# Mixture-of-experts stage with the token rows stationary, float32r weights in three terms, and four result rows per token

## What was changed

- Gate, up and down weights of an expert are packed on the host into one array, so that each of 128 partitions reads 24 KB in one piece, in three loads of 1 MB. In the gate/up part, gate and up columns stand side by side in pieces of 256.
- The gate/up projection becomes float32r: the transposed token rows are stationary, the weights are streamed 256 columns at a time, and three products (rounded x rounded, rounded x rest, rest x rounded) are summed: 48 matmuls of 256 columns for a block. The hidden layer then has tokens on partitions, so two more transposes turn it for the down projection, which keeps its 12 matmuls.
- All weights of an expert are split ahead: ScalarE rounds three pieces of 2,048 columns, VectorE takes the rests (GpSimd those of the first expert), for expert e+2 after the blocks of expert e.
- The modulation is applied once to all rows before they are written to DRAM; gathered rows are only split. The routing weight goes on the hidden layer, on VectorE. ScalarE copies the down result out of PSUM, within the next block.
- The indirect DMA writes each result row, without addition, to a row of its own in `rank_rows` (4 x 1,024 rows). After the last block, 32 loads of 512 KB read them back, and for each tile the four rows are summed, multiplied by the gate and added to the shared expert's sum, which is loaded from `base_rows`.

The core of the diff. Of most hunks only the new lines and their surroundings are shown; the lines they replace are in the kernel above.

```diff
             return stack.enter_context(nc.semaphore(name))
-        zn_dram = nc.dram_tensor("zn_rows", [SEQ + P, D], F32, kind="Internal").ap()
-        acc_dram = nc.dram_tensor("acc_rows", [SEQ + P, D], F32, kind="Internal").ap()
+        h2_dram = nc.dram_tensor("h2_rows", [SEQ, D], F32, kind="Internal").ap()
+        base_dram = nc.dram_tensor("base_rows", [SEQ, D], F32, kind="Internal").ap()
+        rank_dram = nc.dram_tensor("rank_rows", [TOPK * SEQ + P, D], F32, kind="Internal").ap()
...
+                sp.dma_start(h2_dram[t * P:(t + 1) * P, :], zst[:, t % 2, :]).then_inc(zn_out[t % 2], 16)
+
+            def expert(e, slot):
+                for n in range(3):
+                    piece = slice(2048 * n, 2048 * (n + 1))
+                    sp.dma_start(raw[slot][:, piece], exp_w[e][:, piece]).then_inc(weights_in[slot], 16)
             sp.wait_ge(proj_done, LT)
...
+            expert(0, 0)
+            expert(1, 1)
+            for t in range(LT):
+                sp.wait_ge(down_used, 2 * t + 2)
+                sp.dma_start(base_dram[t * P:(t + 1) * P, :], z1[:, t, :]).then_inc(acc_out, 16)
+            sp.wait_ge(acc_out, 16 * LT)
+            sp.wait_ge(ids_ready, 1)
+            expert(2, 2)
+            expert(3, 3)
             sp.dma_start(ln2_rows[:, 0, :], ln2_g.partition_broadcast(P)).then_inc(ln2_in, 16)
             sp.dma_start(ln2_rows[:, 1, :], ln2_b.partition_broadcast(P)).then_inc(ln2_in, 16)
...
+
+            def blocks_before(e):
+                return sp.value_load(nb_tab[0:1, bass.ds(E + e, 1)], min_val=1, max_val=BLOCKS)
+
             with sp.Fori(1, E // 4) as g:
                 for s in range(4):
...
+                    sp.wait_ge(edown, blocks_before(4 * (g - 1) + s + 1))
+                    expert(4 * g + s, s)
+            sp.wait_ge(edown, blocks_before(E - 3))
+            for t in range(6):
+                sp.dma_start(zf[t], base_dram[t * P:(t + 1) * P, :]).then_inc(acc_in[t], 16)
+            sp.wait_ge(edown, blocks_before(E - 2))
+            for t in range(6, LT):
+                sp.dma_start(zf[t], base_dram[t * P:(t + 1) * P, :]).then_inc(acc_in[t], 16)
             total = sp.value_load(nb_tab[0:1, 2 * E:2 * E + 1], min_val=1, max_val=BLOCKS)
...
+            sp.wait_ge(gathered, total * 16 + 32)
+            sp.wait_ge(x_lo_ready, total * 2 + 2)
+            sp.wait_ge(scattered, total * 16 + 32)
             for t in range(LT):
...
+                for k in range(TOPK):
+                    a = k * SEQ + t * P
+                    sp.dma_start(ranks[t][:, k, :], rank_dram[a:a + P, :]).then_inc(ranks_in[t], 16)
             for t in range(LT):
                 sp.wait_ge(final_ready, t + 1)
...
+                sp.dma_start(out[0, t * P:(t + 1) * P, :], zf[t]).then_inc(stored, 16)
...
             for i in range(LT):
                 project(i)
+                if i == 0:
+                    pe.wait_ge(diag_ready, 1)
+                    for m in range(2):
+                        if m:
+                            pe.wait_ge(mod_row_ready, 1)
+                        for h in range(2):
+                            mm = nc.tensor.matmul(bank(4 + 3 * h), ones_t, mod_row[:, m, HALVES[h]], start=True, stop=True)
+                        mm.then_inc(mod_row_done, 1)
                 if i >= 1:
...
+            def block(b, s):
+                ups = [v[:, 0:4096].rearrange("p (f k c) -> p f k c", f=2, k=KD) for v in (high[s % 2], low[s])]
+                downs = [v[:, 4096:EW].rearrange("p (k c) -> p k c", k=2) for v in (high[s % 2], low[s])]
+                pe.wait_ge(x_lo_ready, b * 2 + 2)
+                for f in range(2):
+                    for k in range(KD):
+                        for term, (a, w) in enumerate(((x_hi, ups[0]), (x_hi, ups[1]), (x_lo, ups[0]))):
+                            mm = nc.tensor.matmul(bank(f, 256), a[:, k, :], w[:, f, k, :], start=k == 0 and term == 0,
+                                                  stop=k == KD - 1 and term == 2)
+                    mm.then_inc(eup_done, 1)
+                pe.wait_ge(h_ready, b * 2 + 1)
+                nc.tensor.transpose(bank(6, P), hE[:, 0, :], ident).then_inc(hT_done, 1)
+                pe.wait_ge(gathered, b * 16 + 32)
+                turn_rows()
+                pe.wait_ge(h_ready, b * 2 + 2)
+                nc.tensor.transpose(bank(7, P), hE[:, 1, :], ident).then_inc(hT_done, 1)
+                pe.wait_ge(y_ready, b + 1)
+                for k in range(2):
+                    pe.wait_ge(h_lo_ready, b * 2 + k + 1)
+                    for h in range(2):
+                        for term, (a, w) in enumerate(((h_hi, downs[0]), (h_hi, downs[1]), (h_lo, downs[0]))):
+                            mm = nc.tensor.matmul(bank(4 + h), a[:, k, :], w[:, k, HALVES[h]],
+                                                  start=k == 0 and term == 0, stop=k == 1 and term == 2)
+                mm.then_inc(edown, 1)
+
+            def expert(e, s):
+                pe.wait_ge(low_ready, e * 3 + 1)
+                n, before = table(pe, e)
+                with pe.Fori(0, n) as j:
+                    block(before + j, s)
+
             pe.wait_ge(gathered, 16)
...
+            turn_rows()
+            pe.wait_ge(first_low, 3)
             with pe.Fori(0, E // 4) as g:
                 for s in range(4):
...
+                    expert(4 * g + s, s)
         def stage3_scalar(act):
             def keep_turn(i):
                 act.wait_ge(zT_done, i + 1)
...
+                for n in range(2):
+                    ins = nc.scalar.copy(h2T[:, 4 * n:4 * n + 4, i * P:(i + 1) * P],
...
             nc.scalar.activation(score.rearrange("p t e -> p (t e)"), bank(7, LT * E), ACT.Sigmoid).then_inc(score_ready, 1)
             gate(1)
-            def keep_rows():
-                for k in range(4, KD):
...
+                    piece = slice(2048 * n, 2048 * (n + 1))
+                    nc.scalar.copy(high[s % 2][:, piece], raw[s][:, piece]).then_inc(high_ready, 1)
+
+            def round_rows(n):
+                nc.scalar.copy(x_hi[:, 4 * n:4 * n + 4, :], bank(2 + n).rearrange("p (k t) -> p k t", k=4)).then_inc(x_hi_ready, 1)
+
+            def keep_down():
+                for h in range(2):
+                    ins = nc.scalar.copy(ye[:, HALVES[h]], bank(4 + h))
+                ins.then_inc(y_ready, 1)
+
+            act.wait_ge(logitsT_done, 2)
+            act.wait_ge(up_done, 4)
+            act.wait_ge(weights_in[0], 48)
+            round_weights(0, range(3))
+            act.wait_ge(down_done, 2 * LT)
+            act.wait_ge(weights_in[1], 48)
+            round_weights(1, range(3))
             act.wait_ge(ids_ready, 1)
             act.wait_ge(xT_done, 1)
...
+            round_rows(0)
+            round_rows(1)
+            act.wait_ge(down_used, 2 * LT)
+
+            def block(b, s):
+                for f in range(2):
+                    act.wait_ge(eup_done, b * 2 + f + 1)
+                    nc.scalar.activation(silE[:, f, :], bank(f, P), ACT.Silu).then_inc(esil, 1)
+                    if f == 0:
+                        act.wait_ge(scattered, b * 16 + 16)
+                        keep_down()
+                for f in range(2):
+                    act.wait_ge(hT_done, b * 2 + f + 1)
+                    nc.scalar.copy(h_hi[:, f, :], bank(6 + f, P)).then_inc(h_hi_ready, 1)
+                    act.wait_ge(xT_done, b + 2)
+                    round_rows(f)
+
+            def expert(e, s, uses):
+                n, before = table(act, e)
+                with act.Fori(0, n) as j:
+                    block(before + j, s)
+                if uses is None:
+                    return
+                after = act.value_load(nb_tab[0:1, bass.ds(E + e + 1, 1)], min_val=1, max_val=BLOCKS)
+                act.wait_ge(weights_in[(s + 2) % 4], uses * 48)
+                round_weights((s + 2) % 4, (0, 1))
+                act.wait_ge(edown, after)
+                round_weights((s + 2) % 4, (2,))
+
+            with act.Fori(0, E // 4 - 1) as g:
                 for s in range(4):
...
+                    expert(4 * g + s, s, g + 1 if s < 2 else g + 2)
+            for s in range(4):
+                expert(E - 4 + s, s, E // 4 if s < 2 else None)
+            total = act.value_load(nb_tab[0:1, 2 * E:2 * E + 1], min_val=1, max_val=BLOCKS)
+            act.wait_ge(edown, total)
+            act.wait_ge(scattered, total * 16 + 16)
+            keep_down()
...
                         if i >= 2:
                             dve.wait_ge(zn_out[i % 2], 16 * (i // 2))
                             dve.wait_ge(zT_done, i - 1)
-                        nc.vector.tensor_scalar(zst[:, i % 2, :], z, mv[:, i, 0:1], rstd[:, i:i + 1],
-                                                ALU.subtract, ALU.mult).then_inc(zst_ready, 1)
+                        if i == 0:
+                            dve.wait_ge(mod_row_ready, 2)
+                        row = zst[:, i % 2, :]
```

(124 more changed lines are left out.)

213 lines of the change are left out of this document (51 added, 162 removed).

## The program it belongs to

```python
def _modulate(z, shift, scale):
    return _layernorm(z) * (1.0 + scale) + shift

def _post_norm(z, y, gate, g, b):
    return _layernorm(ALPHA * z + gate * y, g, b)

def _swiglu(t, wg, wu, wd):
    return (jax.nn.silu(t @ wg) * (t @ wu)) @ wd

def _moe(h, router_w, router_bias, exp_wg, exp_wu, exp_wd, sh_wg, sh_wu, sh_wd):
    ...
    gates = jnp.einsum('tk,tke->te', w, jax.nn.one_hot(eidx, N_EXPERTS)).astype(t.dtype)
    def add_expert(acc, xs):
        g_e, wg_e, wu_e, wd_e = xs
        return acc + g_e[:, None] * _swiglu(t, wg_e, wu_e, wd_e), None
    out, _ = lax.scan(add_expert, _swiglu(t, sh_wg, sh_wu, sh_wd), (gates.T, exp_wg, exp_wu, exp_wd))

zl = _post_norm(zl, _moe(_modulate(zl, mod_l[3], mod_l[4]), *moe_p), mod_l[5], ln2_g[l], ln2_b[l])
```

## Baseline

| | us |
|---|---|
| median of 3 runs | 1549.4 (1549.0 to 1554.4) |
| the profiled execution, its span | 1550.8 |
| first gate/up matmul of the experts starts at | 884.2 |
| last down matmul of the experts ends at | 1496.4 |
| TensorE busy, whole span | 1423.3 (92%) |
| VectorE / ScalarE / GpSimd busy, whole span | 892.1 / 420.8 / 364.3 |

### Profiler output for the unedited kernel

The page is one execution under the profiler, slowest core; times in us unless marked ns, Lnnn a source line. Parts: engine busy times, 40 slices in busy tenths (PEclk is TensorE's granted clock), DMA queues, the critical chain, the costliest instruction groups (busy, mean ns, idle before and its releaser), DMA issues.

```text
span 1550.8 us, 24970 instructions
## 1 busy us (share of the span) xinstructions
PE 1423.3 (92%) x8773; PEld 1121.5 (72%) x8774; DVE 892.1 (58%) x1783; ACT 420.8 (27%) x844; POOL 364.3 (23%) x515
## 2 busy tenths in 40 slices
PE   4999998999999989999999899999999999999950
PEld 1654457878988878744434588899988989999950
DVE  5238648888788776344518655545454545454446
ACT  0221033334333335211210133313232232232212
POOL 1001036010000100034320033333332333333337
PEclk9999998999999999999999999999999999999985
DMA  9715410000000001340151799959699798885453
GB/s 320 285 55 169 157 45 1 1 1 1 1 1 1 1 1 48 118 181 28 41 203 55 258 295 337 339 112 303 168 345 287 221 291 241 259 251 108 95 138 160
DMA packets 132191, 229.64 MB, mean 148 GB/s; under 512 B 6269, under 2 KB 99830, under 8 KB 132086
## 3 DMA queue, kind: packets, MB, share of 16 engines
q1 hardware_dynamic: 116262, 170.67, 31.7%
q0 software_dynamic: 15872, 58.20, 15.9%
HBM read 187.96 MB, written 42.47 MB: 149 GB/s over the span
## 4 chain that ended last, share of the span: by engine, by line
PE 59%; DMA 21%; DVE 10%; issue 3%; POOL 2%; DVEq 1%; ACT 1%; SPq 1%; POOLq 0%; ACTq 0%
DMA acc_rows<-arena,id_out 19%; PE psum L633 9%; PE psum L1285 6%; PE psum L524 6%; PE psum L1134 5%; PE psum L644 4%; PE psum L548 4%; PE psum L1177 3%; PE psum L1122 3%; PE psum L1265 2%; PE psum L1267 2%; PE psum L1266 2%; DVE nmax L1642 2%; DVE arena L1523 2%; DVE arena L905 2%
## 5 line engine op out<-in xcount | busy, mean ns | idle before, releaser
L633 PEld LDWEIGHTS psum<-arena 128*128 128x128 f32 x2432 | 277.6, 193 | 13.5 <-issue 9.8
L633 PE MATMUL psum<-arena 128*128 128x128 f32 x2432 | 280.6, 276 | 5.7 <-issue 4.0
L905 DVE SCALAR_TENSOR_TENSOR arena<-psum,w_now,gates 128x512 f32<-128x512 f32 x108 | 76.1, 746 | 187.9 <-DMA acc_rows<-arena,id_out 168.3
L644 PE MATMUL psum<-parts 128*128 128x512 f32 x648 | 163.2, 401 | 15.0 <-DVE parts L898 14.9
L1285 PE MATMUL psum<-arena 128*128 128x64 f32 x1280 | 158.7, 272 | 0.0
L1285 PEld LDWEIGHTS psum<-arena 128*128 128x128 f32 x1280 | 154.9, 194 | 0.5 <-issue 0.5
L644 PEld LDWEIGHTS psum<-parts 128*128 128x128 f32 x648 | 118.3, 189 | 41.2 <-DVE parts L898 18.5
L1642 DVE TENSOR_REDUCE nmax<-psum 128x1 f32<-128x1280 f32 x64 | 95.3, 1488 | 52.6 <-PE psum L1267 52.4
L696 ACT ACTIVATE arena<-psum 128x128 f32<-128x128 f32 x108 | 29.9, 277 | 350.7 <-PE psum L633 350.7
L633 PEld LDWEIGHTS psum<-arena,arena_b 128*128 128x128 f32 x1024 | 116.2, 192 | 3.5 <-issue 2.9
L633 PE MATMUL psum<-arena,arena_b 128*128 128x128 f32 x1024 | 117.2, 275 | 1.0 <-issue 1.0
(11 more groups left out here) (255 smaller groups left out, 2126.0 us busy)
## 6 DMA issues: line engine op xcount, KB each, us to landing
arena<-in_exp_wg SPq DMA_DIRECT2D x24, 1024.0 KB, 8.1
arena<-in_exp_wu SPq DMA_DIRECT2D x24, 1024.0 KB, 12.0
arena<-in_exp_wd SPq DMA_DIRECT2D x24, 1024.0 KB, 15.4
arena<-in_ada_w SPq DMA_DIRECT2D x19, 1024.0 KB, 5.2
arena_b<-in_exp_wg SPq DMA_DIRECT2D x8, 1024.0 KB, 8.9
arena_b<-in_exp_wu SPq DMA_DIRECT2D x8, 1024.0 KB, 11.9
arena_b<-in_exp_wd SPq DMA_DIRECT2D x8, 1024.0 KB, 15.4
arena_b<-in_ada_w SPq DMA_DIRECT2D x5, 1024.0 KB, 12.3
```

The costliest lines, as they stand in the source:

```text
L633: mm = nc.tensor.matmul(bank(f, P, m * P), w[:, k, f * P:(f + 1) * P], xeT[:, k, :], start=k == 0, stop=k == KD - 1)
L644: mm = nc.tensor.matmul(bank(4 + h), a[:, k, :], w[:, k, HALVES[h]], start=k == 0 and term == 0, stop=k == 1 and term == 2)
L905: ins = stt(ye[:, HALVES[h]], bank(4 + h), w_now[:, 0:1], gates[:, 1, HALVES[h]], ALU.mult, ALU.mult)
```

## Timing with the edit

New time over old: 1.056, so slower.

The changed kernel takes 1637.7 us (median of 3 runs, 1634.6 to 1638.6) against 1549.4 before: a ratio of 1.056, with a 95% interval of 1.053 to 1.059. It is slower by 88 us.

| part | before | after | difference | forecast |
|---|---|---|---|---|
| up to the first gate/up matmul of the experts | 884.2 | 915.1 | +30.9 | +6 |
| from there to the last down matmul's end | 612.2 | 597.8 | -14.4 | +15 |
| from there to the end | 54.4 | 123.8 | +69.4 | +50 |

What follows compares the result with a forecast made beforehand. The prediction took TensorE to bound the expert stage. Blocks -15, splits +45, first split +6, DMA waits -15 and end +50 gave +71 us, shaded to +63 for overlap: 1612 us, 8 in 10 within 1545 to 1660.

Steps and rivals of the forecast that it cites:

- TensorE bounds the experts' stretch, so a faster landing buys little: Expert stage: TensorE is busy 97 to 99% of regular stretches, so a shorter indirect DMA wait buys almost nothing.
- A block of 10.1 to 10.9 us, a gain of 15 us over 54 blocks: Expert blocks: gate and up take 5.5 to 6.3 us for 7.3, extra work returns 0.5; about 15 us gained.
- The splits come late at each change of expert, +45 us: Expert changes: VectorE's weight splits make hidden rows some 1.5 us late for TensorE, over 30 experts, +45 us.
- The fewer DMA waits, -15 us: Expert stage: packed loads and result writes without addition mean fewer DMA waits and give back 15 us.
- The start, +6 us: Ahead of the first expert block: the first weight split adds 6 us.
- The end, +50 us: Final normalisation: four more VectorE passes and a wait for GpSimd's pair sum, +5.6 to 7.5 us per tile, +50 us.
- The strongest other side: Expert stage: 0.11 us matmuls and hidden splits give 9.4 us blocks, 100 us less, near 1500 us; any faster result: 0.18.

## Looking back

### Why the prediction was right in its total and wrong in its terms

The forecast was 1612 us (1545 to 1660), slower with a chance of 0.75; measured were 1637.7. The direction and its chief reasons held, but the total came out near partly because misses cancelled.

The misses, in us against the forecast: the blocks 27 better, the start 25 worse, the end 19 worse, the splits and the DMA waits together 3 better. They leave +86 in the profile where the terms added up to +71 and the forecast was shaded to +63. That the total lay inside the range is in part luck.

**The main cause.** The kernel is 86 us longer in the profile, and the largest part is the end: with four result rows for each token, the final normalisation takes 123.8 us instead of 54.4. With that part alone undone (the indirect DMA adds into one row for each token again) the end takes 69.7 us and the kernel 1589.6, so 48 of the 88 us hang on it. The four rows cost 54 us there and give 9 back in the experts' stretch; the other 15 us of the end are the gate and the shared expert's sum, now applied there by two passes for each tile. Another 31 us are lost ahead of the first block. Against all this, the experts' stretch is 14 us shorter: its even blocks gain 42 and the DMA changes some 13, and the weight splits and the turns from expert to expert take, by difference, some 40 of that back.

**TensorE bounds the experts' stretch, so a faster landing buys little: right.** With the adding DMA put back, landings took 6.6 us instead of 5.4 at the median, and the stretch 9 us more in 598.

**A block of 10.1 to 10.9 us, a gain of 15 us over 54 blocks: this step failed, in its sum.** A block takes 9.99 us, against 10.76 before, and the gain is 42 us. The pace of the new matmuls was well estimated (0.115 to 0.13 us; measured 0.120), and so was what comes on top of them (0.5 us). But these terms do not add up to the block that was forecast: 10.76 less 7.3 for the old matmuls, plus 5.5 to 6.3 for the new ones and 0.5, is 9.5 to 10.3 us. By its own terms the forecast should have had a gain of 27 to 70 us here.

**The splits come late at each change of expert, +45 us: right in mechanism, too large, and beside a term left out.** Forecast was that VectorE, which must finish its weight rests first, forms the hidden rows 1.5 us after TensorE needs them, 30 times. TensorE waited for them 29 times, 24.5 us in all; with one of VectorE's three weight rests left out that wait fell to 0.6 us and the stretch by 23.8. So the splits cost at least 24 us; held against the one change of expert without a split (10.67 us from block to block, 11.80 on average) they cost 35, and in neither case 45. The forecast left out TensorE's own turn from expert to expert: 16.9 us of waits, where the kernel before has 4.9. 54 blocks of 9.99 us make 539 of the stretch's 598, and nearly all of the other 58 lie at the 31 changes of expert: 11.80 us from block to block on average there, 9.99 elsewhere, 56 in all. The two waits account for 41 of these; which part of the remaining 15 belongs to the splits and which to the turn was not separated.

**The fewer DMA waits, -15 us: about right.** Packed loads alone, in the kernel before, shortened the stretch by 4 us (612.2 to 608.2) and the run from 1551.7 to 1547.0. The write without addition is worth 9 in the changed kernel. That is 13 together, each from one pair of traces. The kernel before had 31 us beside its 54 blocks of 10.76; the changed one has 58 beside its own, a net of +27 where the terms for splits and DMA waits gave +30.

**The start, +6 us: this step failed, it was +31.** Its 6 us, the rests that VectorE takes ahead of the first block, came out as 5.8. Three things that the diff shows were put at nothing. First, the modulation was moved to the rows before they are stored, and for that TensorE spreads the modulation rows over the partitions at the first tile: 3.9 us. Second, the modulation itself is two VectorE passes of 1.28 us in place of one of 0.81, on a chain that had only 0.4 us to spare in TensorE's 14.61 us for each tile. The period became 15.95, and 8.0 us were lost over the tiles; with the second pass left out 6.7 of them came back. The forecast had left this stage out; it was bound by TensorE alone before, and is not now. Third, GpSimd takes the first expert's rests while VectorE builds the list of rows, and holds it up: three VectorE passes took 4.93, 4.88 and 4.34 us instead of 0.71, 0.71 and 1.22, most of the 12.8 us lost there. With these rests moved to VectorE behind the routing, the passes were back at 0.71 us, the routing ended 13.2 us sooner and the kernel took 1629.1.

Each slow pass lasts about as long as one GpSimd pass (4.97 us) and ends 0.5 to 1.1 us after one ends (877.3, 882.2 and 887.7 us; GpSimd's at 876.7, 881.7 and 886.6), as if it ran only then. A VectorE pass with one input in SBUF and one in PSUM, in the same 15 us, was not slowed: two of them took 1.27 us. The Trainium skill, page "SBUF — State Buffer", section "SBUF: two separate sides", says that VectorE and GpSimd share a port pair under an exclusive lock, held for the whole instruction, and that a VectorE instruction with two SBUF inputs takes it too, against a GpSimd instruction that reads SBUF. By that rule a pass waits for the whole GpSimd pass ahead of it, and the traces here agree: a pass of 0.71 us takes 4.93 beside GpSimd.

**The end, +50 us: right in mechanism, too small.** Forecast were +5.6 to 7.5 us a tile; it was +8.3 (12.42 against 4.08). Four passes were in the sum at 1.2 to 1.5 us and took 1.22. Mis-sized was the wait for GpSimd's sum of two rows, which the forecast's figures leave 0.8 to 1.5 us: it is 4.30 in each tile, since GpSimd comes to it only behind its bias pass (1.80) and then takes 2.33. With the sum on VectorE the period is 10.90 us and the kernel takes 1625.2: the wait went, but a pass of VectorE then meets GpSimd's bias pass and takes 2.71 us instead of 1.22.

**The strongest other side** (1500 us, if a block took 9.4 us and the splits hid inside it) did not come: the block took 9.99 us and the splits showed. Even a block of 9.4 us would have gained only 54 x 0.6 = 32 us more, against 100 lost at the two ends, of which that side had only the 50 of the end.

### What to carry to other kernels

Price a change to a loop at its two ends too: a gain of 0.77 us in each of 54 blocks (42 us) was spent more than twice over by four passes and a handshake in each of 8 tiles at the end, and by 31 us of preparation ahead of the loop. For a stage bound by one engine, write down how much slack the next chain has; here 0.4 us a tile stood against a new 1.75. And add the terms of a sum up again before using it: here the block's own terms gave a block 0.6 us shorter than the one that was carried on. Work moved to an idle GpSimd is not free when VectorE is busy with instructions that read two tensors in SBUF: each of them can wait for a whole GpSimd pass.

### What the runs showed of the hardware that was not expected

- VectorE passes with two inputs in SBUF and GpSimd passes over SBUF wait for one another whole: 0.71 us became 4.93 beside passes of 4.97, and 1.22 became 2.71 beside one of 1.80, which itself became 2.82. In the changed kernel's final part VectorE's passes keep their 1.22 us, as VectorE stands idle during GpSimd's two long ones.
- Three VectorE instructions over 128x1024 float32 take 0.81 us (subtract and multiply by two values for each partition), 1.22 (tensor by tensor) and 1.28 (tensor, value and tensor). Turning the first into the last, to take a tensor in, costs 0.47 us, before any second pass.
- A float32r matmul of 256 streamed columns behind a new 128x128 stationary piece comes every 0.120 us, about half of the 0.235 us for 512 columns (12 of them in 2.82 us, in the kernel before): splitting a stream in two cost almost nothing here.
- TensorE's clock fell during the longer waits of the start: the granted clock is 0.88 on average from 850 to 950 us, where the kernel before has 0.97. Sixteen routing matmuls took 3.60 us instead of 1.96 after a wait of 6.1 us (granted clock 0.66 from 882 to 887 us), and the first matmuls of the first block came every 0.21 us instead of 0.12 for some 4 us after 7.6 us of waiting (granted clock 0.50, the 1.2 GHz level, from 915 to 919 us, and 1.00, 2.4 GHz, from 920).
- Ahead of everything that was changed, traces can lie some 5 us apart: the output projections began at 646.5 us in two of the traces and at 650.6 to 652.1 in the other six. Times of a late stage are better compared from a common point inside the trace.
